# Weight conversions moved in a hybrid decoder layer, small loads ahead of a third x block, value sums on two banks

**Trace summary.** One profiled execution on the slowest core, in us unless ns is written; L12 is line 12 of the kernel. 1 busy time (PEld: TensorE's weight loads), 2 busy tenths in 40 slices (PEclk: granted clock), 3 DMA queues, 4 the chain that ended last, 5 costly groups with the idle time before them and its releaser, 6 DMA issues.

```text
span 1838.3 us, 35815 instructions; the slowest of 8 cores (1816.5 to 1838.3 us)
## 1 busy us (share of the span) xinstructions
PE 1677.0 (91%) x11208; PEld 789.7 (43%) x11208; DVE 1135.8 (62%) x1502; ACT 848.4 (46%) x1537; POOL 229.0 (12%) x477
## 2 busy tenths in 40 slices
PE   3997999878777899999999999999999999999993
PEld 1443444434554444444444444444444444444341
DVE  2874455656554566488388378468568748838736
ACT  3521235445876554355255255345445535526512
POOL 1432210000110101101001001101010110100001
PEclk9998999989788999999999999999999999999997
DMA  9697767666785446766956956766776686695541
GB/s 268 113 139 129 139 154 146 127 167 134 157 171 190 161 137 163 243 218 165 285 160 203 257 184 221 221 214 215 209 229 220 185 249 207 173 285 144 149 149 46
DMA packets 255780, 336.55 MB, mean 183 GB/s; under 512 B 111600, under 2 KB 139504, under 8 KB 254128
## 3 DMA queue, kind: packets, MB, share of 16 engines
q1 hardware_dynamic: 231504, 293.91, 53.5%
q0 software_dynamic: 11360, 33.00, 12.2%
q10 hardware_dynamic: 12736, 7.34, 1.5%
HBM read 321.43 MB, written 51.77 MB: 203 GB/s over the span
## 4 chain that ended last, share of the span: by engine, by line
PE 73%; DMA 7%; DVE 7%; issue 6%; ACT 4%; SPq 2%; POOL 1%; DVEq 0%; ACTq 0%; POOLq 0%
PE ps L732 29%; PE ps L743 15%; PE ps L658 6%; PE ps L706 5%; PE ps L477 5%; DMA tape<-wch 3%; PE ps L473 3%; PE ps L561 2%; PE ps L581 2%; PE ps L622 2%; PE ps L602 2%; PE ps L716 1%; DVE CC L1186 1%; DMA stage<-wz 1%; DMA ring<-tape 1%
## 5 line engine op out<-in xcount | busy, mean ns | idle before, releaser
L732 PE MATMUL ps<-CC,ring 128*128 128x512 bf16 x2816 | 629.3, 380 | 19.8 <-DVE gT L1319 9.2
L732 PEld LDWEIGHTS ps<-CC,ring 128*128 128x128 bf16 x2816 | 274.3, 98 | 361.0 <-issue 37.9
L743 PE MATMUL ps<-ring,gT 128*128 128x512 bf16 x1408 | 306.7, 379 | 0.8 <-DMA ring<-tape 0.7
L997 ACT ACTIVATE cacc<-cacc 128x512 f32<-128x512 f32 x176 | 110.9, 630 | 313.6 <-DVE cacc L1302 313.6
L743 PEld LDWEIGHTS ps<-ring,gT 128*128 128x128 bf16 x1408 | 137.4, 98 | 167.5 <-issue 3.4
L1299 DVE SCALAR_TENSOR_TENSOR cacc<-abuf,cwb,cacc 128x512 f32<-128x512 f32 x176 | 131.8, 749 | 110.7 <-ACT cacc L990 110.5
L903 ACT ACTIVATE junk<-x,mvr 128x1024 bf16<-128x1024 f32 x96 | 109.6, 1141 | 193.2 <-POOL mvr L1432 193.2
L1319 DVE TENSOR_TENSOR gT<-cacc,ps 128x512 bf16<-128x512 f32 x176 | 120.4, 684 | 72.4 <-ACT cacc L997 64.7
L928 ACT ACTIVATE PT<-ps 128x1024 bf16<-128x1024 f32 (+1 forms) x124 | 122.5, 1012 | 68.4 <-PE ps L561 67.8
L987 ACT COPY abuf<-ps 128x512 f32<-128x512 f32 x176 | 101.9, 579 | 98.7 <-PE ps L732 98.7
L1245 DVE SCALAR_TENSOR_TENSOR x<-x,ps 128x1024 f32<-128x1024 f32 x32 | 37.8, 1219 | 171.9 <-PE ps L743 171.9
(11 more groups left out here) (140 smaller groups left out, 1875.5 us busy)
## 6 DMA issues: line engine op xcount, KB each, us to landing
ring<-tape SPq DMA_DIRECT2D x632, 256.0 KB, 3.9
wog<-tape SPq DMA_DIRECT2D x112, 256.0 KB, 5.6
tape<-wch POOLq DMA_DIRECT2D x84, 256.0 KB, 5.5
x<-x SPq DMA_DIRECT2D x32, 512.0 KB, 5.0
out<-x SPq DMA_DIRECT2D x32, 512.0 KB, 2.8
stage<-xT SPq DMA_DIRECT2D x14, 512.0 KB, 16.0
qkscr<-qst SPq DMA_DIRECT2D x40, 128.0 KB, 4.0
CC<-qkscr SPq DMA_DIRECT2D x8, 512.0 KB, 5.8
```

Source lines behind the costliest of these rows:

```text
L732: ins = pe.matmul(ps[:, 2 * half + f % 2, :], lhsT=ring[m % NR][:, 128 * kc:128 * (kc + 1)], rhs=CC[:, kc, 512 * w:512 * (w + 1)], start=( ...
L743: ins = pe.matmul(ps[:, down_bank(tt) + hf, :], lhsT=gT[:, f, 128 * tt:128 * (tt + 1)], rhs=ring[m % NR][:, 512 * hf:512 * (hf + 1)], star ...
```

**Old kernel.**

| what | value |
|---|---|
| time, median of 3 (lowest to highest) | 1844.9 us (1840.71 to 1848.94) |
| profiled execution, its own time | 1839.99 us |
| its span on the slowest core, and range of the cores | 1838.3 us (1816.5 to 1838.3) |
| busy PE / DVE / ACT / POOL | 1677.0 / 1135.8 / 848.4 / 229.0 us |
| PE busy in 40:80, 150:200 (stage one) | 32.58 of 40, 39.86 of 50 us |
| PE busy in 250:300, 300:350, 350:400, 400:450 (attention, first half) | 43.32, 44.12, 38.99, 43.70 of 50 us |
| PE busy in 450:500, 500:550, 550:600, 600:650 (second half, turn to stage three) | 38.88, 39.80, 40.56, 41.73 of 50 us |
| PE busy in 1000:1200 (stage three) | 197.08 of 200 us |
| TensorE clock granted, mean of each core | 0.968 to 0.975 of full |

**Reference program.**

```
h = x @ w_in                     # [q | k | v | u | z], 512 columns each
q, k = partial_rope(q), partial_rope(k)              # first 16 of 64 dims
A = dilated attention of 8 heads, (window, dilation) in (128,1), (512,4), (2048,16),
    the three outputs of a head weighted by their softmax denominators
B = gelu(u) * (w_s[g] (lower triangle 128x128) @ LN(gelu(z)) + b[g])
x = LN1(alpha*x + concat(A, B) @ w_o)
x = LN2(alpha*x + (gelu(causal_dwconv3(x @ w_a)) * (x @ w_b)) @ w_down)   # 2816 wide
x = LN3(alpha*x + sigmoid(x @ w_gate + b) * (p @ w_ple))
```

**Patch.**

- The wait ahead of the GpSimd loads of the spatial weights and the z parameters falls from six casts of ScalarE to four, and the third x block (pieces 16 on) is loaded after these have landed. VectorE waits for the parameters at its first use of them.
- Conversions in stage one are issued beside the chunks of q, k and v (and two of the u chunks after them) alone, two for every three chunks with four in flight, instead of one for every two chunks with two in flight. The last ten of the 84 are issued in the first feed-forward block, and the loads of the last two weights move behind them.
- Windows below 16 put their value sums on banks 4 and 6 in turn; late projections after the first five have bank 7 alone. They are spread evenly (0.66 a step, where it was 1.25 at a window's end and 0.5 elsewhere), and VectorE evicts each one step sooner.
- The stores of query and key block 4 come ahead of the third value load, those of block 5 ahead of the fourth.

```diff
--- before.py
+++ after.py
@@ -25,7 +25,7 @@
 NPT = 6
 NR = 11
 NCHUNK = 84
-EARLY_TAPE = 44
+LAST_TAPE = 10
 NW = 8
 NACC = 64
 
@@ -376,7 +376,7 @@
     NHALF = sum(1 for g in G if g["n16"] == 0)
     LQ, share = {}, float(FILL)
     for q in range(NHALF):
-        share += 1.25 if q in WIN else 0.5
+        share += 0.66
         LQ[q] = min(len(LATE), int(share))
     assert LQ[NHALF - 9] == len(LATE), LQ
 
@@ -413,13 +413,17 @@
 
     DEN = 5
 
+    def late_bank(n):
+
+        return 6 + n % 2 if n < FILL else 7
+
     def num_bank(win):
 
-        return 4 if win < 16 or win >= 28 or win % 2 == 0 else 6
+        return 4 if win >= 28 or win % 2 == 0 else 6
 
     def single(q):
 
-        return q in WIN and (WIN[q] < 16 or WIN[q] >= 28)
+        return q in WIN and WIN[q] >= 28
 
 
     LAST = NG - 24
@@ -496,8 +500,8 @@
 
         def late(n):
             if n >= 2:
-                pe.wait_ge(s_ev2, n - 1)
-            accumulate(LATE[n], 6 + n % 2).then_inc(s_pj2, 1)
+                pe.wait_ge(s_ev2, n - 1 if n < FILL else n)
+            accumulate(LATE[n], late_bank(n)).then_inc(s_pj2, 1)
 
         def spatial(i):
             if i == 0:
@@ -631,9 +635,9 @@
             if q == FIRST[win]:
                 if win % 4 < 2:
                     pe.wait_ge(s_vb[n16][hp_of(win) % 2][win % 4], 16 * VN[n16][win % 4] * (hp_of(win) // 2 + 1))
-                if 0 < win <= 16 or win >= 29:
+                if win >= 29:
                     pe.wait_ge(s_norm, win)
-                elif win >= 18:
+                elif win >= 2:
                     pe.wait_ge(s_norm, win - 1)
                 pe.wait_ge(s_mk, q)
             far_values(g)
@@ -711,6 +715,9 @@
 
         def ple(w, tt, bank):
             pe.wait_ge(s_pT, 16 * (w + 1))
+            if w == 0 and tt == 0:
+                pe.wait_ge(s_wple[0], 16)
+                pe.wait_ge(s_wple[1], 16)
             for hf in range(2):
                 for k in range(2):
                     ins = pe.matmul(ps[:, bank + hf, :], lhsT=pT[:, k, 128 * tt:128 * (tt + 1)],
@@ -756,8 +763,6 @@
             if tt == 3:
                 pe.wait_ge(s_norm, 32)
             transposes(0, tt, 0, TRB[tt])
-        pe.wait_ge(s_wple[0], 16)
-        pe.wait_ge(s_wple[1], 16)
         for w in range(NW):
             if w == 0:
                 pe.wait_ge(s_ct1, 4)
@@ -1064,7 +1069,7 @@
                 bank = j
                 dve.wait_ge(s_rp, n + 1)
             else:
-                bank = 6 + LPLACE[("rope", t8, j)] % 2
+                bank = 7
                 dve.wait_ge(s_pj2, LPLACE[("rope", t8, j)] + 1)
             if j == 0:
                 dve.wait_ge(s_tab, 16 * 4 * (t8 + 1))
@@ -1099,6 +1104,8 @@
             dve.bn_aggr(out=zmv[:, i % 4, 0:2], in_=lnst[:, 0, 0:1, :]).then_inc(s_zmv, 1)
 
         def z_affine(i):
+            if i == 0:
+                dve.wait_ge(s_lz, 16 * 2)
             dve.wait_ge(s_zrs, i + 1)
             n = ch.up(dve.scalar_tensor_tensor(out=zg[i % 4][:], in0=zg[i % 4][:], scalar=zmv[:, i % 4, 0:1], in1=lzg[:],
                                                op0=ALU.subtract, op1=ALU.mult))
@@ -1121,7 +1128,6 @@
             dve.tensor_tensor(out=CC[:, 4:8, 128 * i:128 * (i + 1)], in0=ps[:, bank, :].rearrange("p (a b) -> p a b", b=128),
                               in1=ug[t8 % 2][:, :, 128 * c:128 * (c + 1)], op=ALU.mult).then_inc(s_cg, 1)
 
-        dve.wait_ge(s_lz, 16 * 2)
         for b, (what, t8) in enumerate(BLOCKS):
             if what == "qkv":
                 continue
@@ -1154,7 +1160,7 @@
 
         def late(n):
             kind, t8, c = LATE[n]
-            bank = 6 + n % 2
+            bank = late_bank(n)
             i = 4 * t8 + c
             if kind == "rope":
                 rope(t8, c)
@@ -1234,7 +1240,7 @@
                     dve.wait_ge(s_ln1, 32)
                 affine(0, 0, EARLY_AFF[q])
 
-            while 0 < q <= NHALF + 1 and out_of < max(LQ.get(q - 1, 0) - 1, LQ.get(q - 2, 0)):
+            while 0 < q <= NHALF + 1 and out_of < LQ.get(q - 1, 0):
                 late(out_of)
                 out_of += 1
 
@@ -1352,7 +1358,7 @@
         pc = Tick(nc, "pool_chain")
         n = pc.up(pool.memset(nhalf, -0.5))
         pool.wait_ge(pc.sem, n)
-        cast_wait(pool, 9)
+        pool.wait_ge(s_cta, 4)
         pool.dma_start(out=wsf[:], in_=wsT_d.rearrange("g j i -> j g i")).then_inc(s_wsf, 16)
         pool.dma_start(out=lzg[:], in_=lzg_d[0, :].partition_broadcast(128)).then_inc(s_lz, 16)
         pool.dma_start(out=lzb[:], in_=lzb_d[0, :].partition_broadcast(128)).then_inc(s_lz, 16)
@@ -1375,27 +1381,26 @@
 
         made = 0
 
-        def convert():
+        def convert(most):
 
             nonlocal made
-            if made >= 2:
-                old = made - 2
+            if made >= most:
+                old = made - most
                 pool.wait_ge(s_tape[old % 4], 16 * (old // 4 + 1))
             pool.dma_start(out=tape[made], in_=wch_d[made]).then_inc(s_tape[made % 4], 16)
             made += 1
 
         def convert_between(lo, hi):
 
-            for m in range(lo + 2, hi + 1, 2):
-                if made < EARLY_TAPE:
-                    pool.wait_ge(s_pj, m)
-                    convert()
+            for m in range(lo, hi):
+                if (m - lo) % 3:
+                    pool.wait_ge(s_pj, m + 1)
+                    convert(4)
 
         for t8 in range(NT):
+            if t8 >= 5:
+                convert_between(PLACE[("z", t8 - 1, 3)] + 1, PLACE[("u", t8, 2)])
             for i in range(4 * t8, 4 * t8 + 4):
-                if t8 >= 4:
-                    here = PLACE[("z", t8, i % 4)]
-                    convert_between(PLACE[("z", t8 - 1, 3)] if i % 4 == 0 else here - 1, here)
                 pool.wait_ge(s_zmv, i + 1)
                 n = pc.up(pool.tensor_scalar(out=zmv[:, i % 4, 1:2], in0=zmv[:, i % 4, 1:2], scalar1=EPS, scalar2=None, op0=ALU.add))
                 pool.wait_ge(pc.sem, n)
@@ -1415,14 +1420,14 @@
                 load_xT(6)
             elif t8 in (4, 5):
                 load_xT(7, (4 * (t8 - 4),))
-        convert_between(PLACE[("z", 7, 3)], len(PROJ) - 6)
+        convert_between(PLACE[("z", 7, 3)] + 1, len(PROJ) - 6)
 
         pool.wait_ge(s_cg, 32)
         pool.memset(ones[:], 1.0).then_inc(s_ones, 1)
-        late_tape = NCHUNK - made
+        late_tape = NCHUNK - LAST_TAPE - made
         for k in range(late_tape):
             pool.wait_ge(s_mk, (NG - 28) * (k + 1) // late_tape)
-            convert()
+            convert(2)
 
 
         def mean(ln, w, tt):
@@ -1457,6 +1462,10 @@
                     rstd(2, w - 1, tt)
                 pool.wait_ge(s_pl, 4 * w)
                 load_p(w)
+            else:
+                for k in range(LAST_TAPE):
+                    pool.wait_ge(s_gt, k + 1)
+                    convert(2)
             if w < NW - 1:
                 for tt in range(4):
                     rstd(0, w + 1, tt)
@@ -1477,6 +1486,9 @@
                 sp.dma_start(out=pos_i[:], in_=pos_d[0, :].rearrange("(c t) -> c t", c=16).unsqueeze(1).broadcast_to(
                     [16, 8, 256])).then_inc(s_pos, 16)
         for p in range(8, len(PIECES)):
+            if p == 16:
+                sp.wait_ge(s_wsf, 16)
+                sp.wait_ge(s_lz, 16 * 2)
             load_piece(sp, p)
         sp.dma_start(out=identf[:], in_=ident_d).then_inc(s_idf, 16)
         sp.dma_start(out=cw, in_=cw_d).then_inc(s_cw, 16)
@@ -1596,13 +1608,14 @@
             store_chunk(t8, 6)
             load_qk(t8, 1)
 
+        store_qk(4)
         sp.wait_ge(s_acc, 4)
         load_values(0, 2)
-        store_qk(4)
+        store_qk(5)
         sp.wait_ge(s_acc, 8)
         load_values(0, 3)
-        for t8 in range(5, NT):
-            store_qk(t8)
+        store_qk(6)
+        store_qk(7)
 
         for i in range(4):
             sp.wait_ge(s_vst[i], 16 * 8)
@@ -1658,7 +1671,7 @@
 
         sp.wait_ge(s_acc, 28)
         for i in range(4):
-            sp.wait_ge(s_tape[i], 16 * (NCHUNK // 4))
+            sp.wait_ge(s_tape[i], 16 * ((NCHUNK - LAST_TAPE + 3 - i) // 4))
         load_wo(0)
         load_x(0, 0)
         for nm in LNP[:2]:
@@ -1667,8 +1680,6 @@
             load_x(0, tt)
         for nm in LNP[2:6]:
             sp.dma_start(out=lnp[nm][:], in_=ln_d[nm][0, :].partition_broadcast(128)).then_inc(s_lnp, 16)
-        for k in range(2):
-            sp.dma_start(out=wple[k][:], in_=tape[82 + k]).then_inc(s_wple[k], 16)
         sp.wait_ge(s_norm, 32)
         for m in range(NR):
             ring_load(m)
@@ -1712,6 +1723,11 @@
                 if f % 3 == 1 and f < 24 and w < NW - 1:
                     if f == 1:
                         sp.wait_ge(s_wo, 4 * (w + 2))
+                    if f == 1 and w == 0:
+                        for i in range(4):
+                            sp.wait_ge(s_tape[i], 16 * (NCHUNK // 4))
+                        for k in range(2):
```

(1 more changed line is left out.)

**Outcome.** Run time stayed within half a per cent, down by 0.27%.

The changed kernel takes 1838.99 us (median of 20 runs) against 1842.7 us for the kernel before, run beside it; the ratio is 0.9973, 95% interval 0.9961 to 0.9985. It is faster by 0.27%, some 5 us, where 27 us were forecast. The profiled execution took 1834.98 us, with a span of 1833.3 us on the slowest core. In some executions of every kernel here one half of the chip shows a lower clock and the time rises, up to 2110 us; the ratios and intervals leave these out, the medians of all executions do not, and the profile of the run with the short rope is one of them, though in the part that is read from it no core's granted clock was under 0.95.

A forecast was written before the change was run, and what follows sets the result against it. The prediction took TensorE as the engine the rest waits on, itself held up by waits. Sum: 1844.9 - 15 (normalised z) - 14 (window's output) + 2 (single late bank) = 1818 us, range 1804 to 1834.

The forecast's parts named there:

- Two value banks remove the wait for the window's output: First half of the attention: two banks end TensorE's 24.8 us of waits by construction; 14 us counted as gain.
- the last term: Late projections on one bank: 43 follow an eviction of 0.70 us; with an attention step between two, priced at 2 us.
- The rival that the prediction named: Attention: VectorE's earlier evictions delay masks, TensorE pays 30 us, lower clock eats both gains, about 1848 us; chance of slower 0.05.
- The longest wait stood behind a rope table: First half of the attention: 8.9 us wait behind a table landing in 6.63 us; storing block four's chunks earlier requests it sooner.
- About 15 of the 19.8 us of waits for normalised z go: Stage one: earlier parameter loads and no conversions while a z chunk is pending remove about 15 of TensorE's 19.8 us.
- The x block that was held back: Stage one: third x block, loaded behind the z parameters, is needed two blocks later and should still be in time.
- The last ten conversions go where DMA has room: Last ten conversions move to where DMA has room; fewer in the attention change nothing TensorE waits for; no term in the sum.

The follow-up runs named there:

- the run with the short rope: Changed kernel without two of the three cosine and sine products VectorE reads for each of the eight late rope chunks; 0.9894 of the kernel before.

**Why the prediction was wrong.**

**The main cause.** The change was forecast to bring 27 us and brought about 5. The missing 22 lie in two stages, about half in each: in the first half of the attention 12 us were forecast and 0.2 came, in stage one 15 were forecast and 3.3 came. In the attention the cause is that the second bank for the value sums was taken from the late projections, and the exchange costs more than it gives. With the whole bank part undone (value sums on one bank, late projections on two, their old spacing and evictions) and everything else of the change kept, the kernel ran at 0.9909 of the one before (0.9877 to 0.994), where the full change ran at 0.9973 (0.9961 to 0.9985), and the first half took 177.4 us instead of 185.5. In the full change, TensorE's wait for a window's output fell from 21.2 us per core to under 0.3, while its waits for the bank of the late projections and for masks grew from 5.9 to 24.6 us. In stage one TensorE's waits for normalised z fell by 9.9 us per core, but its waits for ScalarE's evictions of q and k rose by 4.7 (1.1 to 5.8), as the conversions now hold up ScalarE's stores.

**Two value banks remove the wait for the window's output, 14 of 24.8 us are gained, the single late bank costs 2 us.** That the wait goes was right. Its size was read over too long a stretch: of the 24.8 us on the slowest core, 21.0 (12 waits of 15) lie in the first half of the attention. The failed step is the last term: the price of the single late bank, put at 2 us on the grounds that a step of the attention lies between two late projections. The waits that grew are 18.7 us per core:
- Rope, 7.9 us more (2.4 to 10.3). A rope chunk (one that holds the rotated dimensions of q or k) holds its bank for three reads of 0.69 us, 2.2 us in all, not for one eviction of 0.70. Two of the eight late q and k chunks of a block are such, and the next projection is often due before the bank is free. With two of the three reads left out, these waits fell to 2.9 us, those for masks from 7.8 to 4.5, and the stage from 185.5 to 172.0 us. That run spares VectorE 11 us of work as well, so the 13.5 us are an upper bound for what the bank's hold by rope costs.
- Other late chunks, 6.5 us (under 0.3 before): the next projection waits for the eviction of the last.
- Masks, 4.3 us more (3.5 to 7.8). VectorE evicts in program order, one step sooner than before. It stands waiting for a projection, or works on a rope chunk, while the next mask, which the value sums need, waits behind it.

**The rival that the prediction named** (VectorE evicts sooner, masks come late, TensorE pays 0.70 us at each of 43 projections) was put at 30 us, with the end at 1848. This mechanism was on the page and was left out of the sum; it is the second and third item above, 10.8 us. The three reads of a rope chunk, 7.9 us, were in neither account. Together they are 18.7 us, not 30, and no lower clock came with them: the granted clock of the half rose from 0.936 to 0.959.

**Was the wait only hidden behind a floor?** No. With value sums and late projections on one bank each, the first half took 222.4 us and the kernel 1.019 of before. With the bank part undone it took 177.4. A stage bound by scores, exponentials and masks alone would have stayed near 185 in both.

**The longest wait stood behind a rope table (sines and cosines, loaded by DMA), and the new order of stores asks for it earlier.** Right, and worth 6.9 us in that half: with the bank part undone, it took 184.3 us with the old order and 177.4 with the new one. With two value banks that wait is gone in any case, so the two gains need not add up; the full change with the old order of stores was not run.

**About 15 of the 19.8 us of waits for normalised z go, in stage one.** The 19.8 us were those of the slowest core; the mean of the eight is 14.9. Of these 9.9 us went (to 5.0), but stage one got only 3.3 us shorter. The start went the way that was forecast: the first output of the gated branch (B of the reference) came at 46.4 us instead of 50.7. The x block that was held back was forecast to be in time and was just late: on two of the eight cores TensorE's first stand ended with that block's cast (6.3 and 6.1 us) and not with z (3.2 to 6.8 us on the others). Behind the start the z waits of 3.6 to 9.7 us that six cores had are gone, yet nothing was gained (TensorE's waits there are 8.8 us per core before and 8.6 after), since the conversions now go, four in flight, where ScalarE issues its own stores of q and k. One such issue took up to 12.2 us, ScalarE evicted nothing meanwhile, and TensorE waited 5.8 us per core for it (1.1 before). The Trainium skill says, in "DMA: Bandwidth & Descriptors" under "Issuing engines are not separate DMA queues", that DMAs started by the scalar, sync or gpsimd engine run on the same 16 DMA engines and interleave. The traces agree in so far as fewer conversions from GpSimd's queue shorten the issues on ScalarE's; by what way they hold them up, no run here shows. The same section calls the sequencer's time to start a DMA usually small beside the DMA itself: that holds for the median issue here (0.55 us), not for the longest (12.2 us). With two in flight and all else as changed the longest issue on any core was 6.0 us and the waits for those evictions 1.0 us, but z came late again (12.8 us of waits), stage one lasted 252.8 us (249.4 before, 246.1 with the full change), and the kernel stood at 0.9987 of before (0.9962 to 1.0012). The step that failed is one that the forecast took without a reason: that a wait taken away from GpSimd does not come back on the engine whose transfers it now meets.

**The last ten conversions go where DMA has room, and fewer in the attention change nothing.** Wrong in both points, with little effect on the sum. They cost the first feed-forward block 1.8 us on average and 7.8 on the slowest core (102.1 against 94.3 us), where one wait for a weight lasted 6.1 us. The second half of the attention gained 3.0 us. With none of them in the feed-forward part the block took 94.0 us on average again and the second half 151.0, and the kernel 0.998 of before, which is no difference.

**What stays open.** The bank part has four pieces, and only the value banks were undone by themselves; how much of the 8.1 us belongs to the single late bank, to the even spacing and to the eviction one step sooner is read from the waits and not from runs. Two value banks with the old spacing and the later eviction were not tried. Stage lengths are means of eight cores in one execution; stage one took 244.0 to 246.4 us in the five kernels that share it, and 249.4 in the one execution of the kernel before, so its gain is known as 3 to 5 us at best. How the kernel's time with the old store order and the bank part undone compares was not settled; only its stage was.

**What to carry to other kernels.**

Banks are a budget: before giving one a second user, or taking it from one, price the loser by how long its slowest reader holds the bank (here 2.2 us for three rope reads, not 0.70 for an eviction), and by what stands behind that reader in its engine's program. A wait of TensorE that disappears has been gained only if the stage gets shorter; cut both traces at the same instructions on every core and compare lengths ahead of the list of waits. Background transfers on one engine's queue can hold another engine in the issue of its own: move them with an eye on who issues DMAs there.

**What the runs showed of the hardware.**

- The issue of one 128 KB store from ScalarE's queue took 0.55 us as a rule (median of a core); its worst was 3.0 to 12.2 us, by core, in the changed kernel, where up to four DRAM-to-DRAM conversions, and on some cores an x block, from GpSimd's queue were under way; with two conversions in flight the worst was 1.6 to 6.0 us, in the kernel before 1.4 to 5.4. In four more kernels with four in flight it was 0.7 to 13.7 us. ScalarE computed nothing during such an issue.
- In the first half of the attention, with one set of matmuls, the granted clock was 0.894 with 53.5 us of waits, 0.959 with 29.6 and 0.981 with 19.8. The sum of the waits is not all that counts: the kernel before, with 30.2 us, had 0.936. Its longest single wait was 8.4 to 10.9 us, by core, where that of the changed kernel was 2.4 to 3.4. Around one such wait, of 8.9 us, which ended at 390 us on the slowest core, the clock in four stretches of 10 us from 370 us on was 1.00 (the full level, 2.4 GHz), 0.82, 0.66 and 1.00, while TensorE was busy for 10.0, 1.5, 9.6 and 9.4 us.
- Of the 36.9 us between the run with value sums on one bank and the changed kernel, 23.9 were waits and 13.4 longer busy time (169.5 against 156.1 us), so a microsecond of added waits came with about half a microsecond of added busy time. The clock accounts for that as an estimate only (156.1 times 0.959 over 0.894 is 167.5): between the kernel before and the changed one the clock differs (0.936 and 0.959) and the busy time does not (156.0 and 156.1).
